# A streaming encoder step on one core: Part 0 of layer 0 reordered, first expert steps beside its queries, and results taken some steps later beside the gathers

### What does this kernel compute?

```python
def mixer_ab(h, ...):
    qkv, z, beta_l, alpha_l, xb, gb = jnp.split(h @ w_in, AB_SPLITS, axis=-1)
    qkv, conv_a_new = causal_conv(qkv, conv_a_prev, a_conv_w)
    ...
    o, s_new = gated_delta_rule(q, k, v, g, beta, s0, chunk)
    o = rmsnorm(o, a_norm).astype(h.dtype) * jax.nn.silu(z.reshape(bsz, t, A_HEADS, A_DV))
    ...
    ob = hs.astype(h.dtype) * jax.nn.gelu(gb)
    out = jnp.concatenate([o.reshape(bsz, t, A_WIDTH), ob], axis=-1) @ w_out

def peer(h, w_query, sub_keys, u_emb, v_emb):
    ...
        qry = (xb @ w_query).astype(f32).reshape(PEER_BLOCK, PEER_HEADS, 2, PEER_DQ // 2)
        sc = jnp.einsum('thpd,pnd->thpn', qry, sub_keys.astype(f32))
        s1, i1 = lax.top_k(sc[:, :, 0], PEER_TOPK)
        s2, i2 = lax.top_k(sc[:, :, 1], PEER_TOPK)
        ...
        top_s, sel = lax.top_k(cand_s, PEER_TOPK)
        idx = jnp.take_along_axis(cand_i, sel, axis=-1)
        gate = jax.nn.softmax(top_s, axis=-1)
        act = jax.nn.gelu(jnp.einsum('thed,td->the', u_emb[idx], xb).astype(f32))
        return jnp.einsum('the,thed->td', (gate * act).astype(xb.dtype), v_emb[idx])

def trunk(x, ...):
    for l in range(DEPTH):
        ...
        x = x + out
        x = x + peer(rmsnorm(x, p['norm_ffn'][l]), ...)
```

### What does the change do?

It has four pieces.

1. **Start.** ACT loads the table of the square root (`root_table`) before the first norm, and waits for the parameters (`par`) no longer ahead of the first `evac_hT` but at input block 19. The blocks of xb stand ahead of those of z; l2 norms at blocks 12 and 15; the first four convolutions on DVE come ahead of the beta/alpha chain.
2. **Part 0.** 20 of the 24 fills stay in Part 0's chain, the last four come after the out-projection beside norm 2, in other PSUM banks. In the out-projection the RG-LRU half of the mixed rows (j = 4 to 7) comes first, its first block ahead of the transposes of o. DVE scans the RG-LRU ahead of the state updates, POOL multiplies the RG-LRU output ahead of the power for the o norm, ACT squares ahead of a fill's evacuation, and the table of the square root is loaded before norm 2.
3. **Queries of Part 0.** Per query block PE does only the sample's score; the sixteen prompt scores follow, interleaved with the first steps. The rows of queries are kept whole (SC), the first gate and the first ACT step come inside the loop, and the picks of group 1 come at steps 3 to 9.
4. **Beside the gathers.** Part 1 starts four steps later in the plan; residual and norm get steps of their own (`res`, `norm3`, `tick`); in mp=2 the value products of the sample attention stand one step apart on PE, and DVE copies each half's result later, behind more steps; the norm of o is split over `on`, `on1`, and out, residual and queries have new distances.

```diff
-    put(1, 3, (("sq", 1, 0), ("l2", 1, 3), ...
-               ("out", 8, 1.25), ("norm3", 1, 3), ("q", 16, 2.1)))
-    put(2, 163, (... ("smp", 3, 3), ("pvs", 1, 7), ("on", 1, 3), ("out", 8, 1), ("norm3", 1, 3), ("q", 16, 1.5)))
+    put(0, 0.4, (("ts", 16, 0.6),))
+    put(1, 7, (("sq", 1, 0), ("l2", 1, 3), ...
+               ("out", 8, 1.25), ("res", 1, 3), ("norm3", 1, 4), ("q", 16, 2.05)))
+    put(2, 163, (... ("smp", 3, 3), ("pvs", 1, 6), ("pvd", 1, 3), ("on", 1, 0),
+                 ("on1", 2, 1), ("out", 8, 1), ("res", 1, 3), ("norm3", 1, 4), ("q", 16, 1.35)))
+    for j in range(8):
+        plan[2, "pv", j] = plan[(2, "smp", 1) if j < 4 else (2, "pvs", 0)] + j % 4 + 1
...
+        FILL_INV = (1, 1, 1, 1, 1, 1, 0, 1, 1, 0)
...
+            eng.wait_ge(S("ident"), 1)
+            root_table()
             norm(0)
-            eng.wait_ge(par, 16 * 7)
             evac_hT(0)
...
-                    fill((1, 1, 1, 2, 1, 2, 1, 2, 1, 2)[st])
+                    fill(FILL_INV[st])
...
                 upto("mix")
+                if p == 0:
+                    eng.wait_ge(S("ev0b"), 24 - LATE_B)
+                    eng.wait_ge(S("mix_lru"), 1)
+                    eng.wait_ge(S("s1"), 1)
+                    eng.wait_ge(S("sfin"), 1)
+                    out_block(0, 0, 4)
...
             mixer0(0, keep, fill)
-            assert filled[0] == 24
+            assert filled[0] == 24 - LATE_B
+            for n in range(1, 8):
+                if OUT_A[n] == 0:
+                    eng.wait_ge(S("mix_d"), 1)
+                out_block(0, n, OUT_A[n])
+            fill(LATE_B - 1)
+            transposes(2, lambda: fill(1))
+            hT_ready(2)
             eng.wait_ge(S("ev0b"), 24)
...
+                for j in range(16):
+                    if j >= 2:
+                        eng.wait_ge(S("qt"), j - 1)
+                    block_fm(S_Q[0] + j, 4 + j % 2, 0, 160)
+                    if j >= 1:
+                        sample_score(j - 1)
+                sample_score(15)
+                for j in range(16):
+                    upto("ts", j)
...
+                def sample_out(gq):
+                    eng.wait_ge(S("pvs"), gq + 1)
+                    v.tensor_copy(OSs[:, gq, :], PS[:, 5, 128:256]).then_inc(S("os"), 1)
+
                 for gq in range(2 * (1 - ps)):
                     upto("smp", 2 * gq)
+                    if gq:
+                        sample_out(0)
...
-                    upto(*(("pvs", 0) if gq else ("smp", 1)))
-                    eng.wait_ge(S("pvs"), gq + 1)
-                    v.tensor_copy(OSs[:, gq, :], PS[:, 5, 128:256]).then_inc(S("os"), 1)
+                if ps == 0:
+                    upto("pvd")
+                    sample_out(1)
```

More of the change, by code:

```diff
@@ L546, in norm, with root_table, evac_hT @@
                         .then_inc(S("rms"), 1)
-            def evac_hT(k):
+            def root_table():
+                s.activation(tab, ident[:, 0:1], ACT.Sqrt)
+            def evac_hT(k, between=lambda: None):
                 for i, t in enumerate(NORMS[k][1]):
+                    if i:
+                        between()
                     eng.wait_ge(S("tr"), NORM_AT[k] + i + 1)
@@ L701, in mixer0 @@
                     upto("inv", st)
-                    if name == "x3":
-                        eng.wait_ge(S("lru_q"), count("lru_q", p, 1))
-                        s.activation(M.L4, M.L4, ACT.Sqrt, scale=-0.5).then_inc(S("lru_sq"), 1)
                     if INV_A[name]:
@@ L720, in mixer0 @@
                                 cp(M.XM, 0).then_inc(S("inv_a"), 1)
-                    ev((1, 1, 1, 2, 1, 2, 1, 2, 1, 2)[st])
+                    if name == "x2":
+                        eng.wait_ge(S("lru_q"), count("lru_q", p, 1))
+                        s.activation(M.L4, M.L4, ACT.Sqrt, scale=-0.5).then_inc(S("lru_sq"), 1)
+                    ev(FILL_INV[st])
                 upto("vn")
@@ L805, in part1 @@
                 mixer0(1, upto, lambda n: None)
-                upto("out", 7)
+                upto("res")
                 norm(3)
@@ L884, in mixer1 @@
                                          ACT.Copy, scale=la_[:, 50:51]).then_inc(S("mix1"), 1)
-                for j in range(8):
-                    upto("out", j)
+                upto("res")
                 norm(FFN_NORM[mp])
@@ L912, in rsqrt, with norm @@
                 ch.link(v.tensor_tensor(r, r, w, ALU.mult))
-            def norm(k, last=False, between=lambda: None):
+            def norm(k, last=False, between=lambda: None, tick=lambda: None):
                 tiles = NORMS[k][1]
                 for i, t in enumerate(tiles):
+                    tick()
                     R = slice(0, ROWS[t])
@@ L1320, in part1 @@
                 residual(1, upto)
-                norm(3, between=lambda: upto("norm3"))
+                norm(3, between=lambda: upto("norm3"), tick=tick)
                 for j in range(16):
@@ L1397, in mixer1 @@
                 residual(mp, upto)
-                norm(FFN_NORM[mp], between=lambda: upto("norm3"))
+                norm(FFN_NORM[mp], between=lambda: upto("norm3"), tick=tick)
                 for j in range(16):
@@ L1413, in _, with transposes @@
             mm = t_.matmul
-            def transposes(k):
+            def transposes(k, between=lambda: None):
                 for i, t in enumerate(NORMS[k][1]):
+                    if i:
+                        between()
                     eng.wait_ge(S("Hn"), NORM_AT[k] + i + 1)
@@ L1484, in _, with out_block @@
             eng.wait_ge(S("l2_sqrt"), 8)
+            def out_block(mp, n, j):
+                i = S_OUT[mp] + n
+                landed(i)
+                for t in TILES[mp]:
+                    if t == 2:
+                        for q in range(4):
+                            r = mm(PS[32 * q:32 * q + 32, 4, 0:256], mixT[:, j, 128:160],
+                                   W[:, i % WSLOTS, 256 * q:256 * q + 256], start=(n == 0), stop=(n == 7),
+                                   skip_group_check=True)
+                    else:
+                        for half in range(2):
+                            r = mm(PS[:, 2 * t + half, :], mixT[:, j, COL[t]:COL[t] + 128],
+                                   W[:, i % WSLOTS, 512 * half:512 * half + 512], start=(n == 0), stop=(n == 7),
+                                   skip_group_check=True)
+                r.then_inc(S("blk"), 1)
             def mixer0(p, upto, fill):
```

260 lines of the change are left out of this document (148 added, 112 removed).

### What does the profiler show before the change?

One profiled execution on the slowest core, in us unless ns is written; L12 is line 12 of the kernel. 1 busy time (PEld: TensorE's weight loads), 2 busy tenths in 40 slices (PEclk: granted clock), 3 DMA queues, 4 the chain that ended last, 5 costly groups with the idle time before them and its releaser, 6 DMA issues.

```text
span 1928.0 us, 25073 instructions
## 1 busy us (share of the span) xinstructions
PE 1216.3 (63%) x9288; PEld 740.6 (38%) x9288; DVE 1224.4 (64%) x3079; ACT 723.8 (38%) x1937; POOL 722.0 (37%) x651
## 2 busy tenths in 40 slices
PE   6998865565667538866579556666666744444443
PEld 6896752242335306743238224443234500000000
DVE  4541548888755576466755675558765667767664
ACT  2322145534422335265433343237433334333322
POOL 2021025545433343334233443433433444544442
PEclk9999885677778858966689757877779855555555
DMA  5644389999999999999799999999999999999996
GB/s 198 196 142 158 129 314 399 419 399 421 420 417 419 418 421 391 417 418 404 303 363 416 419 420 418 418 420 409 371 420 418 419 421 422 421 421 421 421 421 287
DMA packets 115658, 720.74 MB, mean 374 GB/s; under 512 B 13424, under 2 KB 13552, under 8 KB 41296
## 3 DMA queue, kind: packets, MB, share of 16 engines
q0 software_dynamic: 82944, 604.02, 76.1%
q1 hardware_dynamic: 31584, 113.84, 16.0%
q10 hardware_dynamic: 1008, 1.29, 0.2%
HBM read 714.98 MB, written 4.12 MB: 373 GB/s over the span
## 4 chain that ended last, share of the span: by engine, by line
DMA 45%; PE 28%; DVE 16%; ACT 6%; issue 3%; POOL 1%; ACTq 0%; POOLq 0%; DVEq 0%
DMA sb_AR<-in_uv,sb_idx 42%; PE PS L1434 10%; DVE sb_AR L1016 7%; PE PS L1679 6%; PE PS L1656 2%; DMA sb_W<-in_w 2%; PE PS L1576 2%; PE PS L1699 2%; ACT sb_DG L581 1%; POOL sb_AR L518 1%; DVE sb_AR L1068 1%; ACT sb_gl L578 1%; PE PS L1820 1%; DVE sb_X L1008 1%; DMA sb_lq<-in_lq 1%
## 5 line engine op out<-in xcount | busy, mean ns | idle before, releaser
L518 POOL DMA_INDIRECT sb_AR<-in_uv,sb_idx x576 | 690.6, 1199 | 1033.4 <-PE PS L1679 899.8
L1016 DVE CUSTOM_DVE_ANT_0 sb_AR<-sb_AR 128x1024 f32<-128x1024 f32 x576 | 703.7, 1222 | 449.5 <-DMA sb_AR<-in_uv,sb_idx 444.6
L1679 PE MATMUL PS<-sb_AR,sb_DG 128*32 128x256 f32 x4608 | 511.9, 531 | 574.6 <-ACT sb_DG L581 553.1
L1679 PEld LDWEIGHTS PS<-sb_AR,sb_DG 128*32 128x32 f32 x4608 | 129.5, 130 | 888.5 <-ACT sb_DG L581 795.6
L578 ACT ACTIVATE sb_gl<-sb_dots 128x1 f32<-128x1 f32 x576 | 116.2, 202 | 869.7 <-DVE sb_dots L1016 868.3
L1434 PE MATMUL PS<-sb_hT,sb_W 128*128 128x160 f32 (+1 forms) x2304 | 346.1, 310 | 11.4 <-DMA sb_W<-in_w 5.6
L1434 PEld LDWEIGHTS PS<-sb_hT,sb_W 128*128 128x128 f32 x2304 | 322.1, 208 | 54.3 <-issue 25.4
L581 ACT ACTIVATE sb_DG<-sb_GR,sb_gl 128x32 f32<-128x32 f32 x576 | 185.1, 321 | 18.7
L578 ACT ACT_TABLE_LOAD x68 | 87.2, 1283 | 1.2
L563 ACT ACTIVATE sb_AR<-sb_Hn 32x1024 f32<-32x1024 f32 x72 | 75.8, 1053 | 1.5
L1656 PE MATMUL PS<-sb_W,sb_mixT 128*128 128x512 f32 x128 | 70.9, 681 | 6.3 <-DMA sb_W<-in_w 5.1
(11 more groups left out here) (357 smaller groups left out, 1191.8 us busy)
## 6 DMA issues: line engine op xcount, KB each, us to landing
sb_W<-in_w SPq DMA_DIRECT2D x192, 512.0 KB, 7.9
sb_AR<-in_uv,sb_idx POOLq DMA_INDIRECT x576, 16.6
sb_gB<-in_gains SPq DMA_DIRECT2D x7, 512.0 KB, 7.7
sb_mixT<-in_kc SPq DMA_DIRECT2D x2, 1024.0 KB, 15.0
sb_hT<-in_vc SPq DMA_DIRECT2D x2, 1024.0 KB
out_o_k<-sb_AR SPq DMA_DIRECT2D x1, 1152.0 KB, 9.5
sb_X<-in_x SPq DMA_DIRECT2D x2, 512.0 KB, 8.0
out_o_v<-sb_AR SPq DMA_DIRECT2D x1, 1024.0 KB, 14.5
```

Source lines behind the costliest of these rows:

```text
L518: g.indirect_dma_start(UV[:, sl, :], None, T[f"uv{layer}"], bass.IndirectOffsetOnAxis(ap=idx[:, c:c + 1], axis=0)).then_inc(S(f"uv_in{sl}" ...
L1016: v.tensor_tensor_reduce(UV[:, sl, 0:D], UV[:, sl, 0:D], Hrep[:, u % 2, :], 1.0, 0.0, ALU.mult, ALU.add, dots[:, sl:sl + 1]).then_inc(S("d ...
L1679: r = mm(PS[32 * q:32 * q + 32, 6 + u % 2, 0:256], DG[:, sl, :], UV[:, sl, o:o + 256], start=(c == 0), stop=(c == 31), skip_group_check=True)
```

### How fast was the old version?

| | |
|---|---|
| median of 3 runs | 1928.5 us (1927.88 to 1936.61) |
| the profiled execution | 1929.72 us, span 1928.0 us, so 1.72 us lie outside the span |
| mean granted TensorE clock | 0.732 |
| PE / DVE / ACT / POOL busy | 63% / 64% / 38% / 37% |
| DMA | 720.74 MB, 374 GB/s over the span; the gathers' queue takes 76.1% of the 16 engines' time |
| chain that ended last | DMA 45%, PE 28%, DVE 16%, ACT 6%; the gathers' landing alone 42% |

### Did it help?

Run time went down by 2.8%.

The changed kernel took 1874.32 us (median of 4 runs, 1870.06 to 1875.74) against 1928.19 of the kernel before: a ratio of 0.9715, interval 0.9682 to 0.9748. Measured a second time, on another occasion, it took 1870.78 (5 runs, 1866.56 to 1872.43), ratio 0.9687, interval 0.9667 to 0.9706. The forecast was 1868. The profiled execution took 1875.74 us with a span of 1873.7, against 1929.72 and 1928.0: 54.3 us less span.

The account below looks back on a forecast made before the run. Until 250 us no expert row is fetched; then gathers at 421 GB/s set the time. From the profiled execution: 1929.72 - 36.5 + 1 - 5.8 - 17 - 2 = 1869.4, as a median 1868 us, range 1850 to 1895.

Parts of the forecast that it names:

- Start: Up to the gates: earlier first evacuation, and PE stalls of 1.78, 2.17, 1.89 us gone or shortened; -9.4 us, bounds 5 and 13.
- Inversion: Part 0, a2 to w: six fills fewer, a2 partly back at full clock, less new waits at two stages; -9.9 us.
- The bare stages: Inversion stages x2 and m3, left with no fill behind them: 0.9 us of waiting each, +1.8 together.
- Out-projection, norm 2, queries: Part 0 after w: shorter PE waits, late fills beside norm 2, prompt scores off the way to first pick; -6.5 and -10.4 us.
- First steps: Behind the first gather: queue ran dry because ACT made token rows too late; making them inside the query loop, -5.8 us.
- Sample attention: Gathers around it: later copies and residual cut DVE's waits for PE, 30.8 us, to 10.9; -17 us, bounds 2 and 22.
- Heads of mp=3: Stretch 1300 to 1400: split norms and residual take its loss from 6.9 to 5 us; -2 us.
- Late waits stay: Beside the gathers: PE itself is late, so moved copies still wait and 19 us come back; 1887 us, chance 0.15.
- Chain latency: Part 0: latency, not fills, sets the stages, so 10.7 us of fills return as waits; 1879 us, chance 0.10.
- First steps dry out: Prompt scores at half clock between first additions hold slots; 5.8 us and about 4 more lost; 1878 us, chance 0.10.
- Clock in Part 0: With fewer fills the whole inversion runs at 1.2 GHz; up to +39 us, 1907 us, chance 0.05.
- Slower: PE behind at steps 264 and 136, scores due one step later, so DVE's picks and dots wait; 1930 and more, 0.05.

Follow-up runs that it names:

- Run 7: Changed kernel with the out-projection of mp=2 three steps later on all engines and its query blocks one step apart instead of 1.35; median 1869.0 us.
- run 3: Changed kernel with all 24 fills in Part 0's chain (12 in the inversion instead of 8, none beside norm 2); median 1879.8 us.
- Run 4: Changed kernel with the first eight prompt scores back between the query blocks, the other eight still with the steps; median 1881.6 us.
- Run 6: Changed kernel with the token rows for the first dots and ACT's first step behind all sixteen query blocks again; median 1872.4 us.
- Run 1: Changed kernel with the sample attention's value products of mp=2 in one piece per half and DVE's copies where they were before; median 1879.1 us.
- Run 2: Changed kernel with the residual of mp=2 back at the last out-projection block on DVE and ACT; median 1870.7 us.
- Run 10: Changed kernel with the norm of the attention output (mp=2 and mp=3) in one piece on DVE and ACT again; median 1871.4 us.
- run 8: Changed kernel with the attention heads of mp=3 3.3 steps apart instead of 2.5; median 1871.9 us.

### Why was the prediction right, step by step?

Forecast 1868 with a range from 1850 to 1895; measured 1874.3. The likeliest case happened: an earlier first gather, fewer dry stretches, and little paid back. The median is 6 us above the forecast, the second one 3, and the misses point mostly one way: the start, the sample attention and the heads of mp=3 gave less than forecast, the inversion 1.1 us more. Two slips in the prediction's sums change nothing: half of 1.7 is 0.85 and not 1.0, and the low end takes 1.6 for the start, where its own bound of 13 leaves 3.6.

| step | forecast | measured |
|---|---|---|
| first input block | -4.3 | -4.0 |
| from there to the gates | -5.1 | -2.3 |
| gates to a2 | -0.3 | -0.7 |
| inversion, a2 to w | -9.9 | -11.0 |
| w to the first query block | -7.6 | -8.0 |
| first query block to the first gather | -9.3 | -8.7 |
| **first gather** | **-36.5** | **-34.7** |
| first 50 us behind it | -5.8 | -5.1 (-5.9 from the first gather on) |
| around the sample attention | -17 | -13.2 |
| heads of mp=3 | -2 | +0.7 |

**Start.** The three stalls went as said: 1.78 and 1.89 to nothing, 2.17 to 0.31, 5.5 us in all, of which 2.3 are left. The term that failed is one that the prediction put at nothing: PE's clock in the input blocks. It fell to 1.2 GHz at the end of the beta/alpha products, 0.57 granted from 28 to 36 us. Run 7, where it did not fall, goes from the first input block (13.85) to the gates (75.50) in 61.65 us, the change in 65.52: 3.9 us, 0.7 of them ahead of those products and 3.1 from their start on. The kernel before took 67.81, so without the fall the step would have been -6.2. The prediction looked for the fall in the inversion, where there was none. The table load went as the rows said: the root follows the square directly now, at 6.97 us, where in the kernel before it stood at 8.09 (the row below), so 1.1 us. By an estimate from the 2.66 us of the Trainium skill's page (ScalarE: Activation LUTs, section What ACT_TABLE_LOAD costs) the move would have been more than twice that, and no row here shows such a cost.

```profile
8.09 0.20 ACT L545 ACTIVATE sb_rtn<-sb_ssn 128x1 f32<-128x1 f32 x1
```

**Inversion.** Right, and shown by run 3 to be the fills' doing (5.6 us at w for four of them). The bare stages cost 1.2 us instead of 1.8, and a2 ran at 2.4 GHz at once (2.50 us instead of 4.13), the whole 1.6 instead of half.

**Out-projection, norm 2, queries.** Right, to 0.6 us each; run 3 adds that the late fills pay twice, since they also keep the clock at norm 2. Run 4 shows the scores' price, 6.0 us for the seven of them that lie ahead of the first pick there.

**First steps.** The size was right, the reason in the prediction was not: it said that ACT's token rows came too late. Run 6 puts them back behind the blocks, and the ninth gather stays 17.9 us behind the first. A row of the kernel before shows what the prediction passed over, DVE's wait for the first gate, which ACT made only behind the last query block:

```profile
269.37 0.17 DVE L993 TENSOR_REDUCE sb_gsum<-sb_gt 128x1 f32<-128x16 f32 x1 [19.20 <-ACT sb_gt L569]
```

The token rows held DVE for only 3.87 us more, up to the first dot at 274.40. Now the gate and the silu are made inside the query loop, and PE's last query block ends 9.3 us behind the first gather, with the prompt's scores among the steps, where blocks and scores ended 16.8 us behind it before. Which of the two cured the first steps was not tried.

**Sample attention.** The waits were sized right (1.7 and 6.0 us forecast, 1.87 and 5.73 measured), their price was not. The step that failed is the proportion, 22.1 x 10.9/30.8, which took each us of waiting for the same loss. Run 1: the two copies are 5.3 us. Run 2: the residual's 10.65 is nothing. Run 10: the split norm is nothing. Of the 13.2 us, 7.8 remain without an owner among the edits tried one at a time. Some 2.9 of them lie behind the residual, where the norm stood in one piece (run 2, not isolated); for the other 5 a part may be the new distances in the plan, which no run took back. In the kernel before the two long pauses of POOL lay 14.9 us apart (949.01 and 963.94), in run 1 23.6 (901.78 and 925.35), so the second met slots that had not filled again; that is a reading, not shown by a run. "Late next is PE's own work between the steps" was right and not priced: behind PE's 12.5 us without an addition at the out-projection the two windows from 912 to 920 lose 6.2 of the 8.9 us that are left.

**Heads of mp=3.** The -2 was not met (+0.7), and no run can tell whether the edit did anything: the rate there differs by 4 us between executions (run 8).

**Signs.** Three of the signs named ahead did not come: the gates are at 79.14 instead of near 76, the stretch around the sample attention is at 396 GB/s instead of above 400, and 1250 to 1350 is at 389, just under the 390 for 100 us that was to break the forecast. By its own words the prediction failed that test. The time held because the whole row is worth 7.6 us, 0.7 more than before.

**Rivals.** *Late waits stay*: no. *Chain latency*: no, run 3. *First steps dry out*: no, 394 GB/s. *Clock in Part 0*: not in the inversion, but elsewhere in Part 0. *Slower*: all 216 maxima of the picks together waited 2.7 us; the deadlines one and two steps ahead held.

### What carries over to other kernels?

Ahead of a stretch that a transfer queue bounds, each us on the serial chain counted one to one here, and filler work for later belongs where the chain waits anyway, not between stages that need less cover than it gives. Inside such a stretch a wait is not a price: one of 10.64 us cost nothing by itself, and in the kernel before, with more work in one piece behind it, a dry stretch of 2.9 us followed. So measure the gap without a dot and the rate behind it, and how close the next gap follows, before moving a wait. When two executions of the same kernel differ by 4 us, let windows of the trace decide small edits, and the median only where several runs agree.
